# Hybrid attention/mLSTM/PEER layer on 8 cores: cores own interleaved tokens, attention covers 384 instead of 512 positions, x columns laid out by residue

## The edit

Each core owns the tokens of two residues mod 4 (0 and 1, or 2 and 3) in a block of 128, in place of 64 consecutive tokens. Its window of 512 positions is laid out so that the positions of its own residue pair fill the last 256 columns and the other pair the first 256. The attention takes the last 384 columns only. Conv, running sums and running max need the order of time, so x_m and the gates are multiplied with x read through a view in time order (pairs of neighbouring columns, alternating between the halves), and the silu writes its result back in the layout by residue. The causal mask of the decay matrix acts on two chunks of four in place of one.

```diff
+SEEN = slice(P, S)
+KEYS = S - P
+KC = KEYS // P
-        attn_bias, attn_count = mask_sb[:, 0, :], mask_sb[:, 1, :]
+        attn_bias, attn_count = mask_sb[:, 0, 0:KEYS], mask_sb[:, 1, 0:KEYS]
+        causal = mask_sb[:, 0, KEYS:S].rearrange("p (a t) -> p a t", a=2)
+        def in_order(columns):
+            return columns.rearrange("p (h m c) -> p m h c", h=2, c=2)
+        def in_rows(bank):
+            return bank.rearrange("p (m h c) -> p m h c", h=2, c=2)
+        def own(row):
+            return row[:].rearrange("g (m h c) -> g h m c", h=2, c=2)[:, 1, 3 * S // 16:, :]
-            sp.wait_ge(va_done, NC_)
+            sp.wait_ge(va_done, KC)
# keys (wide)
-                        ins = three(banks[j][:], weights(seg, k, slice(j * P, (j + 1) * P)),
-                                    (x_hi[:, k, :], x_lo[:, k, :]), False, k == 0, k == KD - 1)
+                        ins = three(banks[j][:, 0:KEYS], weights(seg, k, slice(j * P, (j + 1) * P)),
+                                    (x_hi[:, k, SEEN], x_lo[:, k, SEEN]), False, k == 0, k == KD - 1)
# conv input x_m
-                        ins = three(pb[h][:], weights(XM, k, slice(h * P, (h + 1) * P)),
-                                    (x_hi[:, k, :], x_lo[:, k, :]), False, k == 0, k == KD - 1)
+                        ins = three(in_rows(pb[h][:]), weights(XM, k, slice(h * P, (h + 1) * P)),
+                                    (in_order(x_hi[:, k, :]), in_order(x_lo[:, k, :])), False, k == 0, k == KD - 1)
# gates
-            stacked(qb[0][0:LROW + GCOLS, :], wg_hl, lambda k: (x_hi[:, k, :], x_lo[:, k, :]), gates_done)
+            stacked(in_rows(qb[0][0:LROW + GCOLS, :]), wg_hl, lambda k: (in_order(x_hi[:, k, :]), in_order(x_lo[:, k, :])), gates_done)
# scores
-                mm(qb[1 + p % 2][:], qbd[:, p, :], kT[:, p, :], start=True, stop=True).then_inc(s_done, 1)
+                mm(qb[1 + p % 2][:, 0:KEYS], qbd[:, p, :], kT[:, p, 0:KEYS], start=True, stop=True).then_inc(s_done, 1)
# attention values
-                tall(pb[c % 2][:], VA, slice(c * P, (c + 1) * P), va_done, turn_outputs if c == NC_ - 1 else None)
+                tall(pb[c % 2][:], VA, slice((c + 1) * P, (c + 2) * P), va_done,
+                     turn_outputs if c == KC - 1 else None)
...
             values(2)
-            values(3)
...
# ScalarE: tanh of the silu; order of the value copies
-                run(xc[:, h, :], cy[:, h, :], ACT.Tanh, scale=0.5).then_inc(conv_tanh, 1)
+                run(in_order(xc[:, h, :]), in_rows(cy[:, h, :]), ACT.Tanh, scale=0.5).then_inc(conv_tanh, 1)
-            copy_values(2)
             act.wait_ge(wo_a_in, 16)
...
             high_rows(wo_a_hi, wo_a, HALF_K - 1, wo_a_hi_ready)
-            copy_values(3)
+            copy_values(2)
# VectorE
-                v.scalar_tensor_tensor(xc[:, h, :], xc[:, h, :], 1.0, cy[:, h, :], ALU.add,
-                                       ALU.mult).then_inc(xc_ready, 1)
+                halves = in_order(xc[:, h, :]), in_rows(cy[:, h, :])
+                for i in range(2):
+                    turned, plain = (whole[:, :, i, :] for whole in halves)
+                    ins = v.scalar_tensor_tensor(turned, turned, 1.0, plain, ALU.add, ALU.mult)
+                ins.then_inc(xc_ready, 1)
+            v.tensor_copy(in_order(mn[:]), in_rows(gi[:]))
-            v.tensor_tensor(decay[:, NC_ - 1], decay[:, NC_ - 1], causal.unsqueeze(1).to_broadcast([P, MH, T]),
+            v.tensor_tensor(decay[:, 1::2], decay[:, 1::2], causal.unsqueeze(2).to_broadcast([P, 2, MH, T]),
                             ALU.add).then_inc(decay_args, 1)
# host: which token stands where
+def core_places(core):
+    half, rest = np.divmod(np.arange(S), S // 2)
+    within = 4 * (rest // 2) + 2 * half + rest % 2
+    start = (core // 2 + 1) * P - S - 2 * (1 - core % 2)
+    return start + np.arange(S), start + within
```

More of the change, by code:

```diff
@@ L52 @@
 SUBS = 4
-C_IDENT, C_ALPHA, C_FOLD, C_CAUSAL, C_IOTA = 0, P, 2 * P, 3 * P, 3 * P + T
+C_IDENT, C_ALPHA, C_FOLD, C_IOTA = 0, P, 2 * P, 3 * P
 C_EPS, C_ONE, C_COLS = C_IOTA + TOPK, C_IOTA + TOPK + 1, C_IOTA + TOPK + 2
@@ L103, in build @@
         alpha_ident = cst[:, C_ALPHA:C_ALPHA + P]
-        causal = cst[:, C_CAUSAL:C_CAUSAL + T]
         fold2 = cst[:, C_FOLD:C_FOLD + P]
@@ L275, in build, with pairs @@
         dve_step, act_step = sem("dve_step"), sem("act_step")
+        def in_order(columns):
[4 more added lines that the diff above has]
+            return row[:].rearrange("g (m h c) -> g h m c", h=2, c=2)[:, 1, 3 * S // 16:, :]
+        def pairs(row):
+            return row[:].rearrange("g (m c) -> g m c", c=2)
         block = ctx.enter_context(nc.Block())
@@ L458, in turn_weights @@
                 o = (pb[3], qb[3])[p % 2]
-                for c in range(NC_):
+                for c in range(KC):
                     ins = nc.tensor.transpose(o[:, c * P:(c + 1) * P], sw[p % 2][:, c * P:(c + 1) * P], ident)
@@ L494, in _ @@
             for c in range(NC_):
-                nc.tensor.transpose(qb[0][:, c * MH:(c + 1) * MH], gi[:, c * P:(c + 1) * P], ident[0:MH, 0:MH])
+                nc.tensor.transpose(qb[0][:, c * MH:(c + 1) * MH], mn[:, c * P:(c + 1) * P], ident[0:MH, 0:MH])
             nc.tensor.transpose(qb[0][0:T, NC_ * MH:(NC_ + 1) * MH], neg_fm[:], ident[0:MH, 0:MH])
@@ L539, in _ @@
             ins.then_inc(outm_done, 1)
-            pe.wait_ge(va_copied, NC_)
+            pe.wait_ge(va_copied, KC)
             for p in range(PAIRS):
-                for c in range(NC_):
+                for c in range(KC):
                     ins = mm(turned_banks[p][:, 0:P], va[:, c, p * P:(p + 1) * P], pT[p][:, c, :],
-                             start=c == 0, stop=c == NC_ - 1)
+                             start=c == 0, stop=c == KC - 1)
                 ins.then_inc(ot_done, 1)
@@ L723, in copy_keys @@
                 act.wait_ge(k_done, j + 1)
-                run(kT[:, j, :], pb[j][:], ACT.Copy).then_inc(k_copied, 1)
+                run(kT[:, j, 0:KEYS], pb[j][:, 0:KEYS], ACT.Copy).then_inc(k_copied, 1)
             copy_keys(0)
@@ L739, in exp_weights @@
                 act.wait_ge(s_read, p + 1)
-                run(sw[p % 2][:], sw[p % 2][:], ACT.Exp, scale=-1.0, bias=negmax[:, p:p + 1]).then_inc(e_done, 1)
+                run(sw[p % 2][:, 0:KEYS], sw[p % 2][:, 0:KEYS], ACT.Exp, scale=-1.0, bias=negmax[:, p:p + 1]).then_inc(e_done, 1)
             def copy_mlstm_values(c):
@@ L748, in copy_turned @@
                 act.wait_ge(pT_done, p + 1)
-                run(pT[p][:].rearrange("p c t -> p (c t)"), (pb[3], qb[3])[p % 2][:], ACT.Copy).then_inc(pT_copied, 1)
+                run(pT[p][:, 0:KC, :].rearrange("p c t -> p (c t)"), (pb[3], qb[3])[p % 2][:, 0:KEYS], ACT.Copy).then_inc(pT_copied, 1)
             def copy_values(c):
@@ L933, in mask_scores @@
                     dve.wait_ge(pT_done, p - 1)
-                v.tensor_tensor_reduce(out=sw[p % 2][:], in0=qb[1 + p % 2][:], in1=attn_bias,
+                v.tensor_tensor_reduce(out=sw[p % 2][:, 0:KEYS], in0=qb[1 + p % 2][:, 0:KEYS], in1=attn_bias,
                                        scale=-float(AE) ** -0.5, scalar=-LOWEST, op0=ALU.add, op1=ALU.min,
@@ L940, in count_weights @@
                 dve.wait_ge(e_done, p + 1)
-                dep(v.tensor_tensor_reduce(out=sw[p % 2][:], in0=sw[p % 2][:], in1=attn_count, scale=1.0, scalar=0.0,
+                dep(v.tensor_tensor_reduce(out=sw[p % 2][:, 0:KEYS], in0=sw[p % 2][:, 0:KEYS], in1=attn_count, scale=1.0, scalar=0.0,
                                            op0=ALU.mult, op1=ALU.add, accum_out=den[:, p:p + 1]))
                 dep(v.reciprocal(rden[:, p:p + 1], den[:, p:p + 1]))
-                v.tensor_scalar(sw[p % 2][:], sw[p % 2][:], rden[:, p:p + 1], None, ALU.mult).then_inc(p_ready, 1)
+                v.tensor_scalar(sw[p % 2][:, 0:KEYS], sw[p % 2][:, 0:KEYS], rden[:, p:p + 1], None,
+                                ALU.mult).then_inc(p_ready, 1)
             dve.wait_ge(gate_ln, 1)
@@ L953, in _ @@
             dep(v.tensor_tensor_scan(rmax[:], gi[:], gi[:], 0.0, ALU.max, ALU.max))
-            v.tensor_scalar(neg_m[:], rmax[:, OWN], -1.0, None, ALU.mult)
-            dep(v.tensor_tensor(neg_fm[:], rmax[:, OWN], fcum[:, OWN], ALU.add))
+            v.tensor_copy(in_order(mn[:]), in_rows(gi[:]))
+            v.tensor_scalar(pairs(neg_m), own(rmax), -1.0, None, ALU.mult)
+            dep(v.tensor_tensor(pairs(neg_fm), own(rmax), own(fcum), ALU.add))
             v.tensor_scalar(neg_fm[:], neg_fm[:], -1.0, None, ALU.mult).then_inc(rows_ready, 1)
@@ L1242, in _ @@
                                              bass.IndirectOffsetOnAxis(last_idx[:, i:i + 1], 0)).then_inc(arrived, 16)
+def core_places(core):
+    import numpy as np
+    half, rest = np.divmod(np.arange(S), S // 2)
+    within = 4 * (rest // 2) + 2 * half + rest % 2
+    start = (core // 2 + 1) * P - S - 2 * (1 - core % 2)
+    return start + np.arange(S), start + within
 def core_constants(core):
```

(24 more changed lines are left out.)

## The program it belongs to

```python
proj = x @ w_in                       # 1024 -> q_a, k_a, v_a, x_m, v_m, o_m (512 columns each), gates (8)
# attention, 8 heads x 64: the same keys and values serve three causal patterns (window, dilation)
#   (128, 1), (512, 4), (2048, 16); merged by their softmax denominators, so key s counts for query t
#   with (d <= 128) + (d <= 512 and d % 4 == 0) + (d % 16 == 0), d = t - s >= 0
# mLSTM, 4 heads x 128: causal conv of 4 taps over x_m, silu, q and k maps, gates with running sums
#   and a running max over time, v_m; every token before t counts
h = layer_norm(ALPHA * x + concat(attn, mlstm) @ w_out)
# PEER: 8 heads, product keys 128 x 128, top 16 experts per head and token
out = layer_norm(ALPHA * h + sum_k gelu(w_down[e_k] . h) * gate_k * w_up[e_k])
```

## Baseline

| | |
|---|---|
| time, median of 3 runs | 375.8 us (375.22 to 375.82) |
| profiled execution | 375.63 us |
| its span, slowest core (core 7) | 373.8 us (the cores: 367.8 to 373.8) |
| TensorE / VectorE / ScalarE / GpSimd busy | 82% / 61% / 30% / 36% |
| chain that ended last | PE 51%, DVE 19%, DMA 19%, issue 6%, ACT 3% |
| granted TensorE clock, mean by core | 0.933 to 0.964 |
| first indirect load of experts | 159.65 us |
| two halves of a score product (L441), on the chain | 0.86 us; four such products |
| GpSimd's low parts of the key weights, and of the mLSTM value weights | 40.22 to 50.16 us, and 55.14 to 66.69 us |
| VectorE: gate rows ready (end of L956) | 68.33 us, used by PE at 82.69 us |

### Its profile

How to read it: one execution, slowest core, us unless ns; L and a number is a source line. 1 busy time by engine, 2 the same in 40 slices (tenths; PEclk the granted TensorE clock), 3 DMA queues, 4 the chain that set the end, 5 groups by cost and what they waited for, 6 DMA issues and landing times.

```text
span 373.8 us, 3385 instructions; the slowest of 8 cores (367.8 to 373.8 us)
## 1 busy us (share of the span) xinstructions
PE 307.9 (82%) x1107; PEld 173.3 (46%) x1107; DVE 229.0 (61%) x546; ACT 112.7 (30%) x216; POOL 132.8 (36%) x97
## 2 busy tenths in 40 slices
PE   4999999999999998796884976899886697666462
PEld 3788788777888784753221422223421121111110
DVE  0555999508216177499978249954177955555465
ACT  2554864354162945314100050004110003000001
POOL 1000649154081909061252324434343425434000
PEclk9689989999999999999898999889999869999997
DMA  6996540570396079989999999999999999999971
GB/s 120 334 310 192 206 190 3 182 269 0 121 310 244 0 252 322 336 223 307 345 340 338 349 332 349 336 338 342 323 348 344 332 343 342 338 340 339 320 273 28
DMA packets 15121, 99.60 MB, mean 266 GB/s; under 512 B 1852, under 2 KB 2108, under 8 KB 4736
## 3 DMA queue, kind: packets, MB, share of 16 engines
q0 software_dynamic: 9360, 67.11, 52.9%
q1 hardware_dynamic: 5744, 32.27, 27.4%
HBM read 99.12 MB, written 0.26 MB: 266 GB/s over the span
## 4 chain that ended last, share of the span: by engine, by line
PE 51%; DVE 19%; DMA 19%; issue 6%; ACT 3%; POOL 0%; SPq 0%; DVEq 0%; POOLq 0%
PE proj L353 23%; DMA tile<-in_experts,eidx 17%; PE small L642 11%; DVE xd L1166 4%; PE small L407 3%; PE proj L616 3%; DMA raw<-in_w_in 2%; DVE adiag L1174 1%; DVE h L1056 1%; PE proj L622 1%; PE small L510 1%; PE small L441 1%; PE small L602 1%; PE small L591 1%; ACT gel L864 1%
## 5 line engine op out<-in xcount | busy, mean ns | idle before, releaser
L642 PE MATMUL small<-tile,adiag 128*64 128x512 f32 x256 | 127.2, 644 | 46.8 <-DVE adiag L1174 46.6
L1233 POOL DMA_INDIRECT tile<-in_experts,eidx x63 | 69.5, 1103 | 122.7 <-PE small L642 109.3
L1166 DVE CUSTOM_DVE_ANT_0 xd<-tile,h 128x1024 f32<-128x1024 f32 x64 | 78.4, 1224 | 36.8 <-DMA tile<-in_experts,eidx 35.5
L642 PEld LDWEIGHTS small<-tile,adiag 128*64 128x64 f32 x256 | 34.4, 146 | 137.8 <-DVE adiag L1174 81.5
L1210 POOL TENSOR_TENSOR lo<-raw,hi 128x1024 fp32r<-128x1024 f32 x16 | 40.6, 2566 | 47.9 <-ACT hi L681 47.9
L864 ACT ACTIVATE gel<-dots 128x1 f32<-128x1 f32 x64 | 12.8, 204 | 135.5 <-DVE dots L1166 135.4
L1174 DVE TENSOR_SCALAR adiag<-cst,gel,gate 128x64 f32<-128x64 f32 x64 | 22.5, 352 | 29.1 <-ACT gel L864 28.9
L353 PE MATMUL proj<-x_hi,hi 128*128 128x512 f32 x64 | 27.1, 423 | 4.8 <-DVE lo L895 4.8
L353 PE MATMUL proj<-x_lo,hi 128*128 128x512 f32 x64 | 26.8, 419 | 0.0
L353 PE MATMUL proj<-x_hi,lo 128*128 128x512 f32 x64 | 26.7, 417 | 0.0
L353 PE MATMUL proj<-hi,x_hi 128*128 128x512 f32 x64 | 26.6, 416 | 0.0
(11 more groups left out here) (228 smaller groups left out, 410.3 us busy)
## 6 DMA issues: line engine op xcount, KB each, us to landing
raw<-in_w_in SPq DMA_DIRECT2D x10, 1024.0 KB, 9.0
wo_m<-in_w_out SPq DMA_DIRECT2D x1, 2048.0 KB, 14.9
wo_a<-in_w_out SPq DMA_DIRECT2D x1, 2048.0 KB, 13.9
wq_first<-in_w_query SPq DMA_DIRECT2D x2, 1024.0 KB, 7.6
wq_b<-in_w_query SPq DMA_DIRECT2D x1, 2048.0 KB, 15.0
wq_c<-in_w_query SPq DMA_DIRECT2D x1, 2048.0 KB, 20.9
wq_d<-in_w_query SPq DMA_DIRECT2D x1, 2048.0 KB, 26.8
x_raw<-in_xT SPq DMA_DIRECT2D x3, 512.0 KB, 11.5
```

The source lines that it names most:

```text
L642: ins = mm(acc_banks[i][0:T, :], adiag[n % DIAGS][:], tile[n % SLOTS][:, 1, i * 512:(i + 1) * 512], start=False, stop=n == TILES - 1)
L1166: v.tensor_tensor_reduce(out=xd[:], in0=tile[n % SLOTS][:, 0, :], in1=h1[:], scale=1.0, scalar=0.0, op0=ALU.mult, op1=ALU.add, accum_out=d ...
L1233: nc.gpsimd.indirect_dma_start(tile[n % SLOTS][:].rearrange("p a d -> p (a d)"), None, experts, bass.IndirectOffsetOnAxis(eidx[:, n // TOP ...
```

## Forecast, written ahead of the run

TensorE's fixed program was taken to bound the kernel to about 150 us, then expert loads and products; 5.5 - 0.5 + 1.2 + 1.0 - 0.3 = 6.9 us, 6.5 counted on, gave 369.3 us, range 366.0 to 374.0 us.

## On the chip

The kernel now needs 1.5% more time.

The changed kernel takes 382.14 us (380.41 to 382.27) against 375.81 us before: ratio 1.0148, 95% interval 1.0113 to 1.0182. It is slower by 1.5%, where 369.3 us were forecast.

What follows compares the result with a forecast made beforehand.

Steps and rivals of the forecast that it cites:

- the strongest way to the other side: Conv input and gates: x read in pairs at half speed, about 22 us longer, kernel about 391 us; chance of slower 0.16.
- The keys: 96 key matmuls, 512 to 384 columns: 5.5 us saved on the path, less 0.5 us for waits on weights.
- The fourth value chunk: Dropping 24 matmuls of 5.5 us before the output projection gains only 1.2 us, as TensorE waits for turned mLSTM output.
- The block behind: From about 150 us, expert loads and their products, up to the last load, move as a block with their start.
- The sum: Whole kernel: 5.5 - 0.5 + 1.2 + 1.0 - 0.3 = 6.9 us saved, of which 6.5 us counted on.
- the stretch with scores and transposes: Shorter attention scores and transposes on TensorE give about 1 us.
- less 0.3 for VectorE: A few more small operations on VectorE, charged at 0.3 us.
- whole pairs stay together: Conv input and gates: reason for holding full speed the likelier when TensorE reads x in pairs 1 KB apart.

Runs made afterwards that it cites:

- run 16: Not a label: in "the next run 16 bytes on", run means a pair of columns; the kernel before with x read in such pairs took 398.27 us.

## Review

### Why the prediction was wrong

**The main cause.** The prediction took it that TensorE reads a moving x in pairs of columns, alternating between two places 1 KB apart, at full speed, and so put this term at nothing; it gave the slower case as the strongest way to the other side, with a price of 6 us for a quarter slower and 22 us for half speed. That step failed. One matmul of 512 columns took 0.335 us in place of 0.227, on the 112 matmuls of the conv input and the gates. The view put alone into the kernel before made it 386.3 us, 2.6% slower; the whole change without it, the reordering moved to TensorE's writes, took 370.7 us in place of 382.1. The view costs the change 11.4 us; with it the kernel is slower than before, and without it faster.

**How much of it reached the end.** 0.108 us more on 112 matmuls are 12.1 us. In the mean of the eight cores the keys began 10.4 us later (51.19 us in place of 40.78). x_m itself lasted 8.7 us longer in that mean, where 96 times 0.108 are 10.4. A part of what is missing was hidden in the start: on core 7 the granted clock was 1.2 GHz up to 15 us in both kernels, and there a matmul of x_m took 0.427 us with the view and without it (11 and 9 matmuls). Core 7 also ran x_m at a clock of 0.88 from 20 to 36 us before the change and 1.00 after it, so it alone would make the view look cheaper than it is (34.04 us in place of 25.68). About 1.7 us came on top (1.4 on core 7): ScalarE copies the gates ahead of a part of the key weights, the gates were done at 49.0 us in place of 39.6 on core 7, and the keys waited for GpSimd's low part. With the view gone this wait was 0 to 0.4 us.

**The keys, right.** The 96 key matmuls with 384 columns in place of 512 were to save 5.5 us, less 0.5 for weights just in time. 48 of them fell from 10.99 to 8.38 us. With x read plainly the stretch from the first key matmul to the last was 18.4 us in place of 23.2 in the mean of the eight cores, a gain of 4.8.

**The fourth value chunk, right in its place and size.** Dropping one of the four chunks of attention values takes 5.5 us of matmuls away and was to bring only 1.2 us, because the turned mLSTM output waits for ScalarE. From the output gate's projection, ahead of the last value chunks, to the output projection the changed kernel gained just that: TensorE stood idle for 3.46 us, and on core 7 the start of the output gate's projection was 4.1 us late and that of the output projection 2.9 us. With the chunk put back into the version of 370.7 us, the kernel took 370.2 us, the same within the noise.

**The clock, missed.** Nothing was charged for what follows an idle TensorE. On core 7, after the 3.46 us, the granted clock was at 1.2 GHz for most of 134 to 138 us, and ten output matmuls took 3.95 us in place of 2.27. With four useless matmuls in the gap the clock stayed up on all eight cores, that stretch was 1.6 us shorter and the kernel took 379.2 us. This fits the Trainium skill, TensorE: Matmul & The Clock Gate, "HAM oscillation — how this bites in real kernels", which says that a wait can put the array's clock back down; the trace agrees, 1.2 GHz behind 3.46 us of standing still, on six of the eight cores. On the two others the same 3.46 us left the clock up; what decides this stays open. A second stretch of low clock, under the first expert queries, is no part of the loss: it took 1.4 us on core 7 after the change, where core 7 had none before, but every one of the eight kernels measured has it on two to six of its cores, the kernel before on four. What sets it off stays open.

**The block behind, right.** The time from the first load of experts to the end was to stay the same: it was 213.5 to 214.7 us in the mean of 8 cores in all eight kernels, those before and after the change and the six others.

**The sum, right with some luck.** With the view out of the way the first load came 6.6 us earlier than before, where the forecast counted on 6.5, and the kernel took 370.7 us, where the forecast was 369.3. But the parts differ. The keys gave 4.8 us (5.0 in the sum), the stretch with scores and transposes 0.8 (1.0, less 0.3 for VectorE), the dropped chunk 1.2 (1.2). Two terms that the sum did not have nearly cancel: the slower output matmuls cost 1.5 us, and the stretch from them to the first load, which has fewer products with attention values, was 1.2 us shorter.

**Why pairs were held to be free.** The reason given was that whole pairs stay together. In runs of two columns a matmul took 0.335 us (places 1 KB apart) or 0.453 us (16 bytes from one run to the next), in runs of four 0.251 us, in one run 0.227 us. The Trainium skill, SBUF — State Buffer, section "Door 1: The DMA port swizzle", says that two hits in a line of 16 bytes absorb the latency of the memory, and that each step to a new line pays a penalty. By the first, pairs of float32 would be free; here the page and the measurement differ, and the measurement decides. On the write side, pairs to two places of the bank took 0.227 us. The Trainium skill, Advanced Engine Details and Errata, "PSUM Cachelines", says that in PSUM every two elements should be contiguous for best throughput, with which this agrees, and that any pattern with gaps slows matmuls much, with which it does not. Why TensorE reads such views more slowly is not shown; the runs show which views it reads slowly and by how much.

### What to carry to other kernels

A reordering view on a matmul's moving operand is not free even where it keeps pairs of float32 together: put the reordering on the side where TensorE writes, or keep runs of four columns, which cost a tenth, and time one matmul by the distance between starts before the view is built into the longest phase. Ask of each matmul that a change removes what TensorE will wait for next; where the wait is there already, fewer matmuls buy idle time, and a few useless matmuls in it can hold the clock up. Look at a stretch of low clock on all cores before and after, since one core alone can make it look like the work of the change.

### What the runs showed of the hardware that had not been expected

- Moving operand in fp32r, 512 columns, at full clock, from start to start: read in one run 0.227 us (mean 0.229); runs of 4 columns alternating between two places 0.251; runs of 2 alternating between places 1 KB apart 0.335; runs of 2 with the next run 16 bytes on (half of each 16 bytes unused in a pass) 0.453. Of the two jumps tried with pairs the closer one is the dearer; why stays open.
- At the lower clock, 1.2 GHz, the read in pairs 1 KB apart costs nothing more: 0.427 us from start to start with the view and without it, in the first microseconds of x_m.
- The same reordering in pairs on the PSUM side of the matmul: 0.227 us, no cost.
- After 3.46 us of an idle TensorE the granted clock fell to 1.2 GHz on six of eight cores, and on seven of eight in the version with the reordering on the write side; on the others it stayed at 2.4 GHz.
- GpSimd's two low parts of key weights on the chain took 2.6 and 5.5 us (8.10 us together), where the four of before took 2.4 to 2.8 us each (9.94 us). The one of 5.5 us ran beside VectorE's silu products (55.7 to 58.4 us), which before fell into a time in which GpSimd was idle (51.3 to 53.8 us). It was not tried apart.
